# Latent attention on one core: latents, query projections and heads as one program, the rotation by half-swapping transfers, the latents stored untransposed

### What does this kernel compute?

```python
ckr = rmsnorm(x, kv_norm) @ w_dkv
c = rmsnorm(ckr[..., :KV_LORA], kv_lat_norm)          # 256 latent features
kr = rope(ckr[..., KV_LORA:], pos)                    # one rotary key of 64
p = rmsnorm(x, b_norm) @ b_w_in
q = rmsnorm(p[..., :Q_LORA], b_q_norm) @ b_w_uq       # 8 heads of 128 + 64
logits = (q_nope @ k_nope.T + rope(q_rope) @ kr.T) * MLA_SCALE
o = softmax(where(mask, logits, NEG)) @ v             # k_nope, v from c @ w_ukv
x = x + (o * silu(p[..., Q_LORA:])) @ b_w_out
# rope: [x1 * cos - x2 * sin, x1 * sin + x2 * cos] of the two halves of 32 features
```

### Which lines change?

`latent_attention` takes the place of the three functions: one block without barriers inside, on each engine the former parts one after the other in one queue (`latents_pe`, `latents_dve`, ...). What differs within it:

- The query blocks come first (three), then the latents (two), then the rotary key. Their weights, and those of the pairs, are laid out so that one DMA of whole rows brings a block or a pair; a pair's weights are split in two operations (POOL) in place of twelve.
- The rotation: SP copies the halves of raw crosswise into raw_sw (`swap`, four transfers of 32 x 1072, 536 KB together), POOL multiplies raw_sw by a sin with signs (`turn_sin`), DVE multiplies raw by cos (`turn_cos`) and adds (`turn_add`). The products with the rotation matrix are gone, and so is the first rounding and split of raw; a pair has 9 results in PSUM, not 12. The key goes the same way, both products on POOL.
- The latents and the key are stored as they lie, features by rows, in two transfers. PE's transposes, ACT's copies and the six stores of them are gone; PE turns the sample's latents alone (`turn_own`), for own_nat, which was read back from the output before.
- The low half of the latents, c_lo, and of the key are made by POOL, not by DVE.
- Loads for the heads' start (w_ukT, small_q, cache_cT, w_uv, ...) stand in the same SP queue, behind waits for the buffers that they overwrite.
- In the heads' odd steps `turn_probs` stands ahead of the gate chunk on PE, ahead of the next exponential on ACT, and right behind the next row_max on DVE. Even steps are as before.

```diff
-                for k in range(KC):
-                    pe.transpose(bank[b][0:n, P * k:P * k + P], latent[:, k, c:c + n], ident[:, :])
-                pe.transpose(bank[b][0:n, KV_LORA:NATW], rope_k[0:ROPE, c:c + n], ident[0:ROPE, 0:ROPE]).then_inc(nat_full, 1)
...
-                pe.matmul(bank[TURNED[c]][:, 0:w], rotate_r[:, :], part_hi[:, col:col + w], start=True, stop=False)
-                pe.matmul(bank[TURNED[c]][:, 0:w], rotate_r[:, :], part_lo[:, col:col + w], start=False, stop=True).then_inc(turned_full, 1)
...
-            turn_out(0)
-            turn_out(1)
-            sums(1)
-            for t in range(2, NT):
-                turn_out(t)
...
-                pe.wait_ge(raw_split, n + 1)
-                for c, (col, w) in enumerate(CHUNKS):
-                    out = next_bank(n, 9 + c)
-                    pe.matmul(out[:, 0:w], rotate_r[:, :], raw_hi[:, col:col + w], start=True, stop=False)
-                    pe.matmul(out[:, 0:w], rotate_r[:, :], raw_lo[:, col:col + w], start=False, stop=True).then_inc(full, 1)
...
+            def pair_products(n):
+                pe.wait_ge(w_split, BLOCKS - 2 + n + 1)
+                for u in range(USES):
+                    use = USES * n + u
+                    if use >= 8:
+                        pe.wait_ge(taken, use - 7)
+                    else:
+                        pe.wait_ge(*((lat_taken, 15) if use < 3 else (lat_taken, 18) if use < 6 else (sum_taken, 6)))
+                    col, w = CHUNKS[u % 3]
+                    lhs = pair_cols(u // 3)
+                    three_pass(pe, bank[use % 8][:, 0:w], [(qw_hi[n % 2][:, k, lhs], qw_lo[n % 2][:, k, lhs], ql_hi[:, k, col:col + w], ql_lo[:, k, col:col + w])
+                                                           for k in range(KQ)]).then_inc(full, 1)
+                    if use == 4:
+                        sums(1, 2)
+
+            for n in range(C0 + 1):
+                block_products(n)
+            sums(0, 0)
+            sums(0, 1)
+            block_products(C0 + 1, 0)
+            block_products(KR)
+            sums(1, 0)
+            sums(1, 1)
+            for n in range(PAIRS):
+                pair_products(n)
...
+            def take_raw(n):
+                if n:
+                    dve.wait_ge(rope_split, n)
+                    dve.wait_ge(few_stored, 16 * n)
+                for u in range(3):
+                    take(n, u, raw)
...
+            def turn_cos(n):
+                dve.wait_ge(swapped, 64 * n + 64)
+                dve.wait_ge(taken, USES * n + 3)
+                dve.tensor_tensor(raw[:, :], raw[:, :], cos[:, :], ALU.mult).then_inc(turned_cos, 1)
+
+            def turn_add(n):
+                dve.wait_ge(turned_sin, n + 1)
+                dve.wait_ge(turned_cos, n + 1)
+                dve.tensor_tensor(raw[:, :], raw[:, :], raw_sw[:, :], ALU.add).then_inc(rope_ready, 1)
+                dve.wait_ge(rope_rounded, n + 1)
+                dve.tensor_tensor(rope_lo[:, :], raw[:, :], rope_hi[:, :].bitcast(F32), ALU.subtract).then_inc(rope_split, 1)
...
+            dve.wait_ge(q_factor_done, 1)
+            take_raw(0)
+            means(1, c_factor)
+            take_nope(0, 0)
+            turn_cos(0)
+            chain(factors(1, c_factor, 1.0))
+            take_nope(0, 1)
+            turn_add(0)
+            for k in range(KC):
+                last = dve.scalar_tensor_tensor(out=latent[:, k, :], in0=latent[:, k, :], scalar=c_gain[:, k:k + 1], in1=c_factor[:, :],
+                                                op0=ALU.mult, op1=ALU.mult)
+            last.then_inc(c_done, 1)
+            dve.wait_ge(k_turned, 2)
+            dve.tensor_tensor(rope_k[:, :], rope_k[:, :], rope_sw[:, :], ALU.add).then_inc(k_done, 1)
+            for n in range(1, PAIRS):
+                take_raw(n)
+                if n == 1:
+                    dve.wait_ge(k_done, 1)
+                    dve.tensor_copy(rope_own[:, :], rope_k[0:ROPE, 0:N_SAMPLE])
+                    dve.wait_ge(c_done, 1)
+                    dve.tensor_copy(c_own[:, :, :], latent[:, :, 0:N_SAMPLE]).then_inc(own_done, 1)
+                take_nope(n, 0)
+                turn_cos(n)
+                take_nope(n, 1)
+                turn_add(n)
...
+            def turn_sin(n):
+                pool.wait_ge(swapped, 64 * n + 64)
+                pool.tensor_tensor(raw_sw[:, :], raw_sw[:, :], sin[:, :], ALU.mult).then_inc(turned_sin, 1)
+
+            def store_rope(n):
+                pool.wait_ge(rope_split, n + 1)
+                for dst, part in ((dram.q_rope_hi, rope_hi), (dram.q_rope_lo, rope_lo)):
+                    pool.dma_start(dst[2 * ROPE * n:2 * ROPE * n + 2 * ROPE, :], part[:, :]).then_inc(rope_stored, 16)
...
+            split_block(5)
+            split_pair(0)
+            pool.wait_ge(c_squared, 2)
+            pool.tensor_tensor(squares_c[0][:, :], squares_c[0][:, :], squares_c[1][:, :], ALU.add).then_inc(c_added, 1)
+            split_pair(1)
+            turn_sin(0)
+            pool.wait_ge(k_swapped, 64)
+            pool.tensor_tensor(rope_k[:, :], rope_k[:, :], cos[:, :], ALU.mult).then_inc(k_turned, 1)
+            pool.tensor_tensor(rope_sw[:, :], rope_sw[:, :], sin[:, :], ALU.mult).then_inc(k_turned, 1)
+            split_pair(2)
+            store_rope(0)
+            pool.wait_ge(k_rounded, 1)
+            pool.tensor_tensor(rope_k_lo[:, :], rope_k[:, :], rope_k_hi[:, :].bitcast(F32), ALU.subtract).then_inc(k_split, 1)
+            turn_sin(1)
+            pool.wait_ge(c_rounded, 1)
+            pool.memset(c_hi[:, :, 0:KEY0].bitcast(F32), 0.0)
+            pool.memset(c_lo[:, :, 0:KEY0].bitcast(F32), 0.0)
+            pool.tensor_tensor(c_lo[:, :, KEY0:KEY0 + T], latent[:, :, :], c_hi[:, :, KEY0:KEY0 + T].bitcast(F32), ALU.subtract).then_inc(c_split, 1)
+            store_rope(1)
+            split_pair(3)
+            loaded(KW_STEP)
+            split(KW_STEP, flat(kw_hi), flat(kw_lo), KC * DH).then_inc(w_split, 1)
+            turn_sin(2)
+            loaded(G_STEP)
+            scale(G_STEP, b_gain, BLOCKS - 1)
+            store_rope(2)
+            pool.wait_ge(full, USES * (PAIRS - 1))
+            split(G_STEP, flat(g_hi), flat(g_lo), KT * DH).then_inc(w_split, 1)
+            turn_sin(3)
+            store_rope(3)
...
+            def swap(dst, src, done):
+                for o in (0, ROPE):
+                    for a, b in ((0, ROPE // 2), (ROPE // 2, 0)):
+                        sp.dma_start(dst[o + a:o + a + ROPE // 2, :], src[o + b:o + b + ROPE // 2, :]).then_inc(done, 16)
+
+            def swap_queries(n):
+                sp.wait_ge(taken, USES * n + 3)
+                if n:
+                    sp.wait_ge(rope_ready, n)
+                swap(raw_sw, raw, swapped)
...
+            sp.wait_ge(part_split, 2)
+            sp.wait_ge(lat_taken, 3 * BLOCKS)
+            swap(rope_sw, rope_k, k_swapped)
+            swap_queries(0)
+            load_step(6)
+            store_nope(0, 0)
+            store_nope(0, 1)
+            store_few(0)
+            sp.wait_ge(c_done, 1)
+            sp.dma_start(dram.c_out.rearrange("k p t -> p k t"), latent[:, :, :]).then_inc(c_stored, 16)
+            swap_queries(1)
+            sp.wait_ge(k_done, 1)
+            sp.dma_start(dram.r_out, rope_k[0:ROPE, :]).then_inc(c_stored, 16)
+            load_step(7)
+            store_nope(1, 0)
+            store_nope(1, 1)
+            store_few(1)
+            swap_queries(2)
+            load_step(8)
+            load_step(9)
+            store_nope(2, 0)
+            store_nope(2, 1)
+            store_few(2)
+            swap_queries(3)
+            sp.wait_ge(c_stored, 32)
+            sp.wait_ge(own_done, 1)
+            sp.wait_ge(k_split, 1)
+            sp.dma_start(cache_rT[:, :], dram.cache_rT).then_inc(cache_loaded, 16)
+            store_nope(3, 0)
+            sp.wait_ge(full, USES * PAIRS)
+            sp.wait_ge(nope_stored[0], 16)
+            sp.dma_start(query_32[:, :], dram.q_nope[0:DH, :]).then_inc(q_loaded, 16)
+            store_nope(3, 1)
...
+                    if i % 2:
+                        turn_probs(h, i)
                     for c in gate_due(h, i):
                         gate_chunk(h, c)
                     if i == 6 and h + 1 < HEADS:
                         for c in range(3):
                             key_chunk(h + 1, c)
-                    turn_probs(h, i)
+                    if i % 2 == 0:
+                        turn_probs(h, i)
```

988 lines of the change are left out of this document (387 added, 601 removed).

### Where does the old version spend its time?

One profiled execution on the slowest core, in us unless ns is written; L12 is line 12 of the kernel. 1 busy time (PEld: TensorE's weight loads), 2 busy tenths in 40 slices (PEclk: granted clock), 3 DMA queues, 4 the chain that ended last, 5 costly groups with the idle time before them and its releaser, 6 DMA issues. The chain is left out here.

```text
span 1527.8 us, 22173 instructions
## 1 busy us (share of the span) xinstructions
PE 1350.0 (88%) x8706; PEld 1290.6 (84%) x8706; DVE 728.2 (48%) x1379; ACT 441.5 (29%) x826; POOL 521.3 (34%) x600
## 2 busy tenths in 40 slices
PE   7989999999999999679888678688999999996996
PEld 6988999999999999579888578578899888995996
DVE  5446353545454544443327336326665566653213
ACT  5313232313232323332113311124433334432101
POOL 7424525252524251126647142401222122201441
PEclk9989999999999999989989789789999999997998
DMA  5231212131212110165320043701122211203523
GB/s 202 73 93 38 85 59 70 50 98 49 66 56 92 55 63 9 36 207 171 99 73 1 25 151 144 211 5 44 29 65 58 65 43 33 54 12 120 158 71 127
DMA packets 77375, 120.70 MB, mean 79 GB/s; under 512 B 15776, under 2 KB 55152, under 8 KB 77024
## 3 DMA queue, kind: packets, MB, share of 16 engines
q1 hardware_dynamic: 74848, 110.60, 22.9%
q0 software_dynamic: 2432, 8.78, 2.2%
HBM read 82.41 MB, written 36.95 MB: 78 GB/s over the span
## 5 line engine op out<-in xcount | busy, mean ns | idle before, releaser
L79 PE MATMUL psum<-act,fox_slot_hi 128*128 128x358 f32 (+1 forms) x552 | 184.2, 334 | 9.8 <-DVE act L809 9.8
L80 PE MATMUL psum<-act,fox_slot_hi 128*128 128x358 f32 (+1 forms) x552 | 181.6, 329 | 0.0
L81 PE MATMUL psum<-act,fox_slot_lo 128*128 128x358 f32 (+1 forms) x552 | 181.3, 329 | 0.0
L1092 POOL TENSOR_SCALAR fox_rows<-fox_f_keys,fox_f_query 128x144 f32<-128x144 f32 (+3 forms) x64 | 51.7, 808 | 209.8 <-PE psum L618 209.5
L79 PEld LDWEIGHTS psum<-act,fox_slot_hi 128*128 128x128 f32 x552 | 105.4, 191 | 14.7 <-DVE act L809 11.4
L80 PEld LDWEIGHTS psum<-act,fox_slot_hi 128*128 128x128 f32 x552 | 105.3, 191 | 0.1
L81 PEld LDWEIGHTS psum<-act,fox_slot_lo 128*128 128x128 f32 x552 | 105.2, 191 | 0.0
L739 ACT ACTIVATE fox_pT_hi<-psum 128x512 fp32r<-128x512 f32 (+3 forms) x112 | 52.4, 505 | 167.3 <-PE psum L618 167.3
L81 PE MATMUL psum<-fox_slot_hi,act 128*128 128x256 f32 (+1 forms) x288 | 81.7, 284 | 0.0
L79 PE MATMUL psum<-fox_slot_hi,act 128*128 128x256 f32 (+1 forms) x288 | 81.7, 284 | 0.0
L80 PE MATMUL psum<-fox_slot_lo,act 128*128 128x256 f32 (+1 forms) x288 | 81.7, 284 | 0.0
(11 more groups left out here) (409 smaller groups left out, 4091.9 us busy)
## 6 DMA issues: line engine op xcount, KB each, us to landing
fox_x<-in_xT SPq DMA_DIRECT2D x8, 536.0 KB, 9.5
out<-fox_key SPq DMA_DIRECT2D x8, 536.0 KB, 2.7
mix_o_in<-gated SPq DMA_DIRECT2D x8, 536.0 KB, 4.7
mix_resid<-in_xT SPq DMA_DIRECT2D x8, 536.0 KB, 3.9
resid_b<-mix_resid SPq DMA_DIRECT2D x8, 536.0 KB, 2.7
q_nope<-q_nope SPq DMA_DIRECT2D x8, 536.0 KB, 2.7
mla_query<-q_nope SPq DMA_DIRECT2D x8, 536.0 KB, 5.0
end_o_in<-gated_b SPq DMA_DIRECT2D x8, 536.0 KB, 4.2
```

What stands on the lines that cost most here:

```text
L79: pe.matmul(out, lh, rh, start=start and k == 0, stop=False)
L80: pe.matmul(out, lh, rl, start=False, stop=False)
L81: last = pe.matmul(out, ll, rh, start=False, stop=stop and k == n - 1)
L1092: chain(pool.tensor_scalar(row[:, KEY_META:KEY_META + live], f_keys[h % 2][:, 0:live], 1.0, f_query[:, i + 1, h:h + 1], ALU.mult, ALU.add))
```

### How long did it take before?

| what | us |
|---|---|
| median of 3 runs (lowest, highest) | 1529.35 (1524.61, 1533.46) |
| the profiled execution, its own time | 1529.62 |
| its span, first to last instruction | 1527.8 |
| first product of `latents` | 771.02 |
| first product of `queries` | 887.36 |
| first product of `mla_heads` | 968.81 |
| first product with w_uv (last part of the sample) | 1012.77 |

### Faster or slower?

Run time went down by 2.4%.

The changed kernel took 1492.30 us (median of 4 runs, 1491.26 to 1497.25), the kernel before on the same chip 1530.21 (1524.61 to 1533.46): ratio 0.9759, 95% interval 0.9732 to 0.9787. It is 37.9 us faster, where 60 were forecast; 1492.3 lies inside the stated range, but 22 above the forecast, outside the forecast's own 1458 to 1484 and 2 from rival A's time. Its profiled execution took 1492.32 (span 1490.5).

What follows compares the result with a forecast made beforehand. TensorE, busy 1350.0 of 1527.8 us, was taken as the bound. From 1529.62, minus 55.0 from latents to sample products (241.75 to 186.8, including 16.5 of waits) and minus 4.6 in the heads gave 1470; 8-in-10 range 1451 to 1496.

Steps and rivals of the forecast that it cites:

- rival A: Pairs: each DVE operation on SBUF alone waits 1.9 us for POOL; two terms 28 instead of 7.5; 1490 us, chance 0.17.
- absorbed query to w_uv: Absorbed query to last sample products: 30.1 us as now, plus 0.5 (0 to 5) waiting for small_q.
- Clock: Latents to sample products: shorter idles remain, so some products run at the lower clock level; 4.0 us (0 to 8).
- rotation loop: Pairs: take, swap, turn and split of raw against PE's 13.4 us a pair; waits 4.5 us (0 to 20).
- first to second pair: Between the first two raw takes DVE also does the key-value factor and latent work; PE waits 3.0 us (0 to 10).
- key chunks: After the pairs: they wait for the last nope take, their takes queued behind the fourth rotation; 2.5 us (0.5 to 5).
- the second sum: Latents: second sum of squares hidden behind the key block's products, leaving a wait of 2.0 us (1.8 to 3).
- the fourth pair's weight split: Pairs: POOL reaches it late, after the latents' low half (5.0) and two stores; part of the 4.5 us.
- The swap: Rotation in the pairs: four SBUF transfers estimated at 3.9 us from first issue to last landing (2.6 to 6.0).
- its sign: What would show rival A: PE waits of 5 us a pair, with sin or the key's turn on POOL over 4 us.
- The heads: Odd steps: earlier transposes of probabilities halve the 9.2 us of waits for pT_lo; minus 4.6 (minus 9.2 to plus 10).
- Rival C: Heads' odd steps: next exponential and rescale stand behind copies and subtracts, 2.1 us a step; slower, 1542 us, chance 0.05.

Runs made afterwards that it cites:

- Experiment 4: Changed kernel with both nope takes ahead of the product with cos and the key's takes ahead of the fourth pair's rotation; 1485.38 us, 0.9695.
- 3: Also written `few_stores`: changed kernel with the pairs' rope stores writing only 48 of 1072 columns, so part of the computation is left out; 1486.86 us, 0.9704.
- Experiment 5: Changed kernel with the queues between latents and heads reordered, no work added or taken; 1474.27 us, 0.9644.
- Experiments 8 to 11: Experiment 5 with SP issuing rope stores, sin and c_lo earlier on POOL; then c_lo zeroed, or small columns copied aside, or that with c_lo on DVE; 1478.57, 1471.06, 1476.68, 1470.20 us.
- 2: Changed kernel with the key's products with cos and sin on DVE, not POOL; 1489.73 us, 0.9712.
- 7: Experiment 5 with rope stores issued by SP behind the next swap, and the key's products and c_lo on DVE; 1473.76 us, 0.963.
- 11: Also written `few_copy_dve`: `few_copy` with c_lo made by DVE behind the fourth raw take; 1470.20 us, 0.9609.
- few_copy: Experiment 5 with SP issuing rope stores, sin and c_lo earlier on POOL, and small rotary columns stored from an ACT copy; 1476.68 us, 0.965.

### Why was the prediction right and wrong?

The stretch by the prediction's terms, in us; measured from the rows above (own time of the pairs 324 x 0.165; "absorbed query to w_uv" has the sample's transposes in it, 0.2). "Clock" is what is left over. PE's timeline bears it out: waits aside, the products between 852.4 and 951.4 take 10.4 us more than at 0.164 each; 58 of them stand 0.29 to 0.30 apart, which makes 7.7 of it, and the rest is lost in the first steps behind the waits.

| term | forecast | measured |
|---|---|---|
| six latent blocks, second sum and its wait | 77.8 | 76.9 |
| pairs, own products | 53.5 | 53.5 |
| rotation loop (4.84, 0.65; weight split 1.70) | 4.5 | 7.2 |
| first to second pair (5.37, 1.17) | 3.0 | 6.5 |
| key chunks (9.36, 1.28) | 2.5 | 10.6 |
| key and two gate chunks, own products | 10.9 | 10.9 |
| absorbed query to w_uv | 30.6 | 34.2 |
| clock | 4.0 | 10.2 |
| sum | 186.8 | 210.0 |

- **Right:** PE's removed work and the five removed waits. No wait over 10 us is left, the key block hides the second sum (1.8 against 2.0), and the fourth pair's weight split is late (1.70), as the prediction said. The mechanism of the gain holds; the sizes of the new waits don't. That 1492.3 still lies in the range is partly luck: the range reaches there for rival A's sake, and A's sum isn't what was measured.
- **The key chunks, the term most mis-sized** (2.5, measured 10.6, beyond its far end of 5). The step said they "wait for the last nope take", but did not follow that take back: it stands behind cos in DVE's queue, and cos behind the swap. Experiment 4 shows the order (1.85 left), 3 the swap (1.42 left, but 2.96 for key_lo); either change alone takes most of it away.
- **The swap** was costed alone, at 3.9, from the nearest transfers. It took 4.3 with little beside it, and 6.2 to 7.5 beside 1 MB of stores or more. The prediction spoke of POOL's queue, but not of what the stores issued there do to a swap issued at the same moment.
- **First to second pair:** the limit was set too late. PE was given 17 results from the pair's start, to the second raw take; the second nope part, behind the factor steps, is needed after 14, 4.5 us earlier (3 x 1.49). And the five stretched operations lost 8.0 us against 1.27 each, where three to five meetings at 0.8 were counted. Experiment 5 takes this wait away by order (1.3 left).
- **The loop and the port.** Rival A's mechanism is there: operations on SBUF wait to the end of POOL's, to the full 4.56. But A put the two terms at 28; they measured 13.7, and its sign, sin or the key's turn over 4 us, didn't come (3.6 at most). Its 1490 is close because the key chunks and the clock, which it didn't raise, are in the total. With the same port and the order changed (5), the stretch is near the forecast. Experiments 8 to 11 show that one port meeting, c_lo, and one small store held the same take, so that removing either gave 0.6 to 2.3 and both 3.9.
- **Clock:** 10.2, since waits of 5 and 9 us remain and what follows them runs at the lower level: of the 58 products, 19 stand behind the wait of 5.37, 7 behind that of 4.84, 21 behind those of 9.36 and 1.28. So the most of it follows from the waits; the other 11 open the pairs, behind the second sum. Of the 3.6 more from the absorbed query on, 1.9 is a longer wait for probs_s (2.9, before 1.0). That is a meeting with POOL again, in a place that no term had: DVE's rescale at 972.25 took 2.42 beside POOL's split of gate weights (972.03, 2.34), the next one alone 0.51.
- **The heads:** sign and place right, size short: -4.6 forecast, -10.8 measured, 7.6 of it the reorder. Only the wait for pT_lo was counted; those for value_lo, key_lo and, ahead of the products with the values (L79), pT_lo shrank as well. Rival C didn't come: max is a releaser for 1.6 us in all, 1.2 before.
- **Outside:** 2.6 in stages that the change leaves as they were, 2.0 from there to the latents; both were counted at nothing. The twelve later profiles have 128.4 to 132.5 us in that last part, the changed kernel 131.1 and the one profile of before 129.07, so scatter is enough to explain it; a small cost isn't excluded.

### What carries over to other kernels?

Follow each new wait back through the whole queue of the engine that ends it: here the dear one was a take that needed nothing from a transfer but stood behind an instruction that did. Cost a transfer with the bytes issued around it, not alone. Where two engines hold each other, look at which operations meet, not at the sum of their busy time. Moving one operation (2, 7, 11) gave 2 to 7 us by the medians, with intervals that touch or overlap, and the wait moved elsewhere; an order that puts what TensorE needs next ahead of everything gave 18 to 19 (5).

### What did the runs show of the hardware that was not expected?

- Both engines lengthen when they meet: POOL's 1072-column product took 2.50 alone and 3.53 beside DVE's, while DVE's ended 1.1 to 1.2 after POOL's first.
- A copy of 64 x 32 on DVE took 2.31 beside POOL's product with sin in `few_copy` and `few_copy_dve`, 2.51 beside POOL's low half of the key in `few_stores`, and 0.16 or 0.17 in the other versions: the meeting, not the size, sets it.
- A store of 24 KB, 1.4 us in the earlier trace rows, held its source for 8 us behind 2.9 MB issued in the 6 us ahead of it.
